# Scan of a Mamba-2 branch on ScalarE: order of the output copies, and one exponential per chunk instead of two

## What was changed

On ScalarE the three output copies of chunk c-4 go ahead of the squares of chunk c-1 instead of between squares, logarithm, exponential and scaled copies. The exponential of the decays of chunk c+2 becomes one instruction over both banks (2 x 384 columns) and stands between logarithm and exponential; the copy of the values goes ahead of the scaled copies. The signal of the decays is counted per chunk, and TensorE waits for it before it writes either bank of the next chunk.

```diff
--- before.py
+++ after.py
@@ -487,8 +487,8 @@
             def decays(l, c):
                 for hb in range(2):
                     n = 2 * c + hb
-                    if n >= 2:
-                        on.wait_ge(*dl_ok.at(l, n - 2))
+                    if c >= 1:
+                        on.wait_ge(*dl_ok.at(l, c - 1))
                     pe.matmul(ps[n % 2][:, 0:384], lhsT=RW["Dl"][0:66, c * 128:(c + 1) * 128],
                               rhs=RW["Dr"][0:66, hb * 384:(hb + 1) * 384], start=True, stop=False)
                     pe.matmul(ps[n % 2][:, 0:384], lhsT=ident_b, rhs=negm3_b, start=False,
@@ -552,7 +552,7 @@
                         turn1(l, c - 3)
                     for kt in values_at(c):
                         values(kt)
-                on.wait_ge(*dl_ok.at(l, 31))
+                on.wait_ge(*dl_ok.at(l, 15))
                 scores_qk(l, 0)
                 values(15)
                 turn1(l, 13)
@@ -612,7 +612,7 @@
                         on.wait_ge(*c_dve.at(l, 3, "e"))
                     if i == 3:
                         decays(l, 1)
-                        on.wait_ge(*dl_ok.at(l, 3))
+                        on.wait_ge(*dl_ok.at(l, 1))
                     if i >= 6:
                         on.wait_ge(*cz_act.at(l, i - 6))
                     for kc in range(8):
@@ -819,15 +819,14 @@
                 act.activation(out=d, in_=d, func=AF.Ln, bias=1.0).then_inc(*dt_act.did(l))
 
             def decays(l, c):
-                for hb in range(2):
-                    n = 2 * c + hb
-                    on.wait_ge(*dm_mm.at(l, n))
-                    if c == 1 and hb == 0:
-                        on.wait_ge(*c_dve.at(l, 3, "kv"))
-                    if c >= 2:
-                        on.wait_ge(*mt_ok.at(l, c - 2))
-                    act.activation(out=MY["dL%d" % (c % 2)][:, hb * 384:(hb + 1) * 384], in_=ps[n % 2][:, 0:384],
-                                   func=AF.Exp).then_inc(*dl_ok.did(l, n))
+                on.wait_ge(*dm_mm.at(l, 2 * c + 1))
+                if c == 1:
+                    on.wait_ge(*c_dve.at(l, 3, "kv"))
+                if c >= 2:
+                    on.wait_ge(*mt_ok.at(l, c - 2))
+                act.activation(out=MY["dL%d" % (c % 2)].rearrange("p (b n) -> p b n", b=2),
+                               in_=psa[:, 0:1024].rearrange("p (b n) -> p b n", b=2)[:, :, 0:384],
+                               func=AF.Exp).then_inc(*dl_ok.did(l, c))
 
             def probs(l, p):
                 w = P[p][2]
@@ -843,6 +842,9 @@
             def ssd(l):
                 for c in range(19):
                     k = c - 1
+                    if 0 <= c - 4 < 16:
+                        for j in range(3):
+                            out(l, c - 4, j)
                     if 0 <= k < 16:
                         y = XS(k)
                         ms, rs = SM["ms"][:, 2 * k:2 * k + 2], SM["rs"][:, 2 * k:2 * k + 2]
@@ -850,31 +852,25 @@
                         for g in range(2):
                             act.activation(out=SM["junk%d" % g], in_=y[:, g * 192:(g + 1) * 192], func=AF.Square,
                                            accum_out=ms[:, g:g + 1]).then_inc(*gn_act.did(l, k, "ms", g))
-                    if 0 <= c - 4 < 16:
-                        out(l, c - 4, 0)
                     if 0 <= k < 16:
                         on.wait_ge(*gn_act.at(l, k, "ms", 1))
                         act.activation(out=rs, in_=ms, func=AF.Ln, scale=1.0 / 192.0, bias=1e-5).then_inc(*gn_act.did(l, k, "ln"))
-                    if 0 <= c - 4 < 16:
-                        out(l, c - 4, 1)
+                    if c + 2 < 16:
+                        decays(l, c + 2)
                     if 0 <= k < 16:
                         on.wait_ge(*gn_act.at(l, k, "ln"))
                         act.activation(out=rs, in_=rs, func=AF.Exp, scale=-0.5).then_inc(*gn_act.did(l, k, "rs"))
-                    if 0 <= c - 4 < 16:
-                        out(l, c - 4, 2)
-                    if 0 <= k < 16:
-                        on.wait_ge(*gn_act.at(l, k, "rs"))
-                        for g in range(2):
-                            act.activation(out=y[:, g * 192:(g + 1) * 192], in_=y[:, g * 192:(g + 1) * 192], func=AF.Copy,
-                                           scale=rs[:, g:g + 1]).then_inc(*(gn_act.did(l, k) if g else gn_act.did(l, k, 0)))
-                    if c + 2 < 16:
-                        decays(l, c + 2)
                     for kt in values_at(c) if c < 17 else []:
                         on.wait_ge(*v_mm.at(l, kt))
                         if kt == 10:
                             on.wait_ge(*ssd_mm.at(l, 10, "diag"))
                         act.activation(out=V(kt).rearrange("p (h e) -> p h e", e=66)[:, :, 0:64],
                                        in_=ps[2][:, 0:384].rearrange("p (h e) -> p h e", e=64), func=AF.Copy).then_inc(*v_act.did(l, kt))
+                    if 0 <= k < 16:
+                        on.wait_ge(*gn_act.at(l, k, "rs"))
+                        for g in range(2):
+                            act.activation(out=y[:, g * 192:(g + 1) * 192], in_=y[:, g * 192:(g + 1) * 192], func=AF.Copy,
+                                           scale=rs[:, g:g + 1]).then_inc(*(gn_act.did(l, k) if g else gn_act.did(l, k, 0)))
                     if c in (16, 17):
                         probs(l, c - 16)
 
@@ -1071,7 +1067,7 @@
                 dve.tensor_scalar(out=neg, in0=pos, scalar1=-1.0, scalar2=None, op0=ALU.mult).then_inc(*dt_dve.did(l, "neg"))
 
             def decayed(l, c):
-                on.wait_ge(*dl_ok.at(l, 2 * c + 1))
+                on.wait_ge(*dl_ok.at(l, c))
                 on.wait_ge(*cb_mm.at(l, c))
                 dve.tensor_tensor(out=MY["MT%d" % (c % 2)].rearrange("p (g r l) -> p g r l", g=2, r=3),
                                   in0=ps[4][:, 0:256].rearrange("p (g l) -> p g l", g=2).unsqueeze(2).to_broadcast([128, 2, 3, 128]),
```

## What the kernel has to compute

```python
def ssd_chunked(xh, dt, a, bh, ch):
    ...
    a_cs = jnp.cumsum(la, axis=-1)
    scores = jnp.einsum('bclhn,bcshn->bhcls', cc, bc) * segsum_exp(a_cs)
    y_diag = jnp.einsum('bhcls,bcshp->bclhp', scores, xd)
    decay_states = jnp.exp(a_cs[..., -1:] - a_cs)
    states = jnp.einsum('bclhn,bhcl,bclhp->bchpn', bc, decay_states, xd)
    ...
    y_off = jnp.einsum('bclhn,bchpn,bhcl->bclhp', cc, prev, jnp.exp(a_cs))
    return (y_diag + y_off).reshape(b, s, h, p)

def ssd_branch(...):
    ...
    y = ssd_chunked(xh, dt, a, bh, ch) + xh * d_skip.astype(f32)[:, None]
    y = y.reshape(b, s, D_SSD).astype(s_x.dtype)
    g = (y * jax.nn.silu(s_z)).reshape(b, s, SSD_GROUPS, D_SSD // SSD_GROUPS)
    g = rmsnorm(g, norm_g.reshape(SSD_GROUPS, D_SSD // SSD_GROUPS), SSD_NORM_EPS)
    return g.reshape(b, s, D_SSD)
```

## Where the time went without the edit

| quantity | value |
|---|---|
| time, median of 3 runs | 990.36 us |
| profiled execution | 991.88 us; span of the slowest core 990.3 us (cores 982.6 to 990.3) |
| busy, TensorE / ScalarE / VectorE / GpSimd | 828.8 / 601.0 / 573.3 / 174.8 us |
| scan of layer 0 | about 259 to 322 us of the span |
| scan, 274 to 298 us: busy ScalarE / VectorE / TensorE | 22.83 / 20.87 / 16.11 us, granted TensorE clock 0.79 |
| scan, 298 to 320 us: busy ScalarE / VectorE / TensorE | 18.79 / 16.43 / 14.01 us, granted TensorE clock 0.73 |

### One profiled run, no edit

One profiled execution on the slowest core, in us unless ns is written; L12 is line 12 of the kernel. 1 busy time (PEld: TensorE's weight loads), 2 busy tenths in 40 slices (PEclk: granted clock), 3 DMA queues, 4 the chain that ended last, 5 costly groups with the idle time before them and its releaser, 6 DMA issues.

```text
span 990.3 us, 17776 instructions; the slowest of 8 cores (982.6 to 990.3 us)
## 1 busy us (share of the span) xinstructions
PE 828.8 (84%) x5968; PEld 450.4 (45%) x5968; DVE 573.3 (58%) x894; ACT 601.0 (61%) x1118; POOL 174.8 (18%) x196
## 2 busy tenths in 40 slices
PE   1789889989765888889999988998977588887995
PEld 0344444534443555553445444553545355555442
DVE  0598746772786354533657474667278645553376
ACT  2652556764598888782432155675569888787333
POOL 1020000067465000001000000007756400000000
PEclk9999989999787999999999999999977799999998
DMA  8891202200000890008661120220000096000045
GB/s 177 247 132 29 33 1 38 32 23 1 1 1 1 160 268 2 2 2 164 183 149 14 21 32 1 39 33 22 1 1 1 1 207 220 2 1 2 1 152 189
DMA packets 46210, 63.99 MB, mean 65 GB/s; under 512 B 5318, under 2 KB 25338, under 8 KB 46042
## 3 DMA queue, kind: packets, MB, share of 16 engines
q1 hardware_dynamic: 25034, 43.52, 14.0%
q0 software_dynamic: 20224, 18.99, 13.4%
q10 hardware_dynamic: 864, 0.35, 0.1%
HBM read 64.74 MB, written 17.45 MB: 83 GB/s over the span
## 4 chain that ended last, share of the span: by engine, by line
PE 57%; ACT 17%; DVE 11%; issue 9%; POOL 2%; DMA 2%; SPq 0%; DVEq 0%; ACTq 0%; POOLq 0%
PE psa L367 19%; PE psa L715 11%; ACT xn_sb L835 6%; PE psa L654 5%; PE psa L619 4%; PE psa L483 4%; ACT ring L835 3%; PE psa L386 2%; DMA xT_sb<-xT 2%; PE psa L642 2%; PE psa L375 2%; DVE scr_sb L1026 2%; PE psa L637 1%; PE psa L674 1%; DVE ring L1183 1%
## 5 line engine op out<-in xcount | busy, mean ns | idle before, releaser
L367 PE MATMUL psa<-xn_sb,ring 128*128 128x512 bf16 (+1 forms) x1112 | 255.4, 387 | 1.8 <-ACT scr_sb L788 1.8
L367 PEld LDWEIGHTS psa<-xn_sb,ring 128*128 128x128 bf16 (+1 forms) x1112 | 110.6, 100 | 135.4 <-issue 16.5
L835 ACT ACTIVATE xn_sb<-psa 128x1024 bf16<-128x1024 f32 (+2 forms) x160 | 139.4, 895 | 26.7 <-PE psa L654 20.3
L742 ACT ACTIVATE xn_sb<-xT_sb 128x512 bf16<-128x512 f32 x96 | 58.8, 627 | 100.6 <-DVE xT_sb L1237 85.5
L1026 DVE SCALAR_TENSOR_TENSOR scr_sb<-scr_sb,vec_sb 128x1024 f32<-128x1024 f32 x72 | 92.1, 1283 | 36.2 <-ACT scr_sb L788 30.8
L1271 POOL DMA_DIRECT2D ring<-w_in x14 | 12.5, 894 | 491.8 <-PE psa L367 229.0
L654 PE MATMUL psa<-xn_sb,scr_sb 128*128 128x512 bf16 x240 | 68.6, 356 | 13.9 <-ACT xn_sb L835 4.6
L835 ACT ACTIVATE ring<-psa 128x1024 bf16<-128x1024 f32 (+1 forms) x80 | 71.7, 896 | 12.5 <-PE psa L654 9.1
L654 PE MATMUL psa<-xn_sb,ring 128*128 128x512 bf16 x240 | 66.1, 345 | 13.9 <-ACT xn_sb L835 8.7
L1237 DVE TENSOR_TENSOR xT_sb<-xT_sb,psa 128x512 f32<-128x512 f32 x64 | 43.8, 684 | 57.0 <-PE psa L715 56.9
L983 DVE SCALAR_TENSOR_TENSOR xn_sb<-xT_sb,vec_sb,scr_sb 128x512 bf16<-128x512 f32 x64 | 43.8, 744 | 32.4 <-ACT scr_sb L751 32.4
(11 more groups left out here) (182 smaller groups left out, 1546.2 us busy)
## 6 DMA issues: line engine op xcount, KB each, us to landing
xT_sb<-xT SPq DMA_DIRECT2D x64, 256.0 KB, 13.3
x1T<-xT_sb SPq DMA_DIRECT2D x32, 256.0 KB, 4.1
xT_sb<-x1T SPq DMA_DIRECT2D x32, 256.0 KB, 12.8
outT<-xT_sb SPq DMA_DIRECT2D x32, 256.0 KB, 2.3
ring<-w_in POOLq DMA_DIRECT2D x6, 1024.0 KB, 17.1
ring<-w_in POOLq DMA_DIRECT2D x6, 768.0 KB, 7.4
ring<-w_out POOLq DMA_DIRECT2D x2, 1024.0 KB, 18.6
scr_sb<-w_out POOLq DMA_DIRECT2D x4, 512.0 KB, 27.8
```

The costliest lines, as they stand in the source:

```text
L367: ins = pe.matmul(ps[psi][0:m, :], lhsT=W(s, kc, c0, m), rhs=XN(tb, kc), start=kc == 0, stop=kc == 7)
L742: act.activation(out=XN(tb, c), in_=XT(c, tb * 512, 512), func=AF.Square).then_inc(*sq_ok.did(n, tb, c))
L835: act.activation(out=PT(p)[:, 0:w], in_=psa[:, (p % 2) * 1024:(p % 2) * 1024 + w], func=AF.Exp, scale=scale).then_inc(*p_act.did(l, p))
```

## Forecast, written ahead of the run

A loop through all engines was taken to bound the scan at 3.83 us a chunk; 4.2 us from the chunks and 1.2 us at the scan ends make 5.4 us, giving 985.0 us, range 981.3 to 988.8.

## On the chip

The edit saved 0.5% of the run time.

The kernel takes 985.85 us (median of 5 runs) where it took 990.36 us: 4.5 us less. The ratio of undisturbed runs is 0.995, with a 95% interval of 0.9933 to 0.9966. Some executions on this chip are longer because all cores of a die show a lower granted clock; all ratios here leave them out.

A forecast was written before the change was run, and what follows sets the result against it.

The forecast's parts named there:

- a loop through all engines: In the scan, a chain through all engines sets the end at 3.83 us a chunk; early copies release TensorE about 1.7 us earlier.
- The wait for the copy: TensorE's turn waits 16.7 us in 12 chunks for ScalarE's third output copy; not all of it comes back.
- The two limits: In the scan, ScalarE's work at about 3.5 us a chunk, and the VectorE-TensorE loop at 3.4 us at full clock.
- mixture of clocks: The scan runs at both TensorE clocks, low (loop 3.88 us) and full (3.4), so about 3.67 us a chunk.
- a little: In ScalarE's step, what the logarithm, now right behind the squares, gives back of the saving; no figure given.
- The chunk: Each scan chunk takes about 3.67 us, a gain of 0.16 us x 13 chunks x 2 layers = 4.2 us.
- The end of the scan: Copies leave the way from last squares to first attention probabilities, saving about 0.6 us x 2 = 1.2 us.
- The merge of the exponentials: In ScalarE's step, one exponential for two, 0.86 us together before, should save about 0.1 us.

## Looking back

### Why the prediction was right, and which of its terms were off

The forecast was 985.0 us (981.3 to 988.8), from 5.4 us of gain in and behind the scans. Measured were 985.85 us, and 4.38 us of gain there. The direction and the mechanism held: a loop through all engines that the early copies open. The terms did not all hold, and that their errors partly cancel was luck.

**The main cause.** Before the change TensorE's turn of a chunk stood in front of the next chunk's matmuls and waited for an output copy that ScalarE made behind squares of a later y, and these waited for GpSimd and y. On core 3, at full clock, this loop took 7.29 us for two chunks, and y came 3.65 us apart. With the copies first, TensorE is released ahead of the squares, and y comes 3.50 us apart, at the pace of VectorE with TensorE. The squares show that the loop is open: before, they started 0.09 us after GpSimd's signal in 15 of 16 chunks; after, up to 1.37 us after it. In the mean of 8 cores the scans fell from 53.14 and 53.44 us to 50.41 and 50.79 us from y of chunk 1 to y of chunk 15. Up to the first probabilities the open loop is worth 1.4 us a scan at full clock, 2.8 of the 4.38 us; the rest lies in scans in which the granted clock was partly low before (0.84 to 0.90 in their middle) and was low less often after.

That this pays depends on the rest of the new order. With the copies moved alone, ScalarE's step grew from 3.65 to 4.07 us, because logarithm, exponential and scaled copies then stood 0.3 us apart with nothing between them, and the kernel took 996.39 us, 0.56% more than before. With the decays between logarithm and exponential and the values ahead of the scaled copies, the step stayed at 3.66 us. The merged exponential is not what carries the gain: alone, at its old place, it changed nothing to the good (993.55 us, ratio 1.0016), and the new order without it still gained 3.80 of the 4.38 us in the scans (that kernel took 989.32 us; where it lost the rest stands under the merge of the exponentials).

**The wait for the copy is not the gain.** The prediction said that of the 16.7 us that TensorE waits for the copy in layer 0 only a part comes back, since two limits stand close behind: ScalarE's own step, and the pace of VectorE with TensorE. Right: y's time there fell by 2.73 us. After the change TensorE still waits 9.8 us for the copy, beside the way of y.

**The two limits, in the wrong order.** ScalarE was put at about 3.5 us a step, VectorE with TensorE at 3.4 us at full clock and 3.67 at the mixture of clocks that was expected, so ScalarE was to be the faster. Measured were 3.66 and 3.50 us. ScalarE's step was mis-sized on three counts. Its base, 3.58 us of work, was read as the step less 0.15 us of named idle time; but squares that need not wait start 0.37 us behind the start of the copy of the values (0.50 us long), that is 0.13 us before its end, so about 3.45 us is the better estimate. The merged exponential was to save about 0.1 us; its successor starts 0.70 us behind it, against 0.74 for two before. And the logarithm starts 0.32 us after the read of the squares' sum has started, where the copy that stood there started 0.10 us after it: 0.22 us lost, not "a little". Together 3.45 - 0.04 + 0.22 = 3.63 us, an estimate close to the 3.66 measured.

**The chunk.** Predicted were 3.67 us a chunk; in the mean it was 50.41 / 14 = 3.60 us in layer 0. The low clock was taken over from the slowest core, 0.82 from 278 to 306 us. Four of the eight cores had 1.00 there already before the change, and after it all had 0.94 or more. A scan that had full clock before gained 1.4 us up to the first probabilities, one that had the low clock up to 3 us. The prediction had no term for a clock that changes, and why it rose was not tested.

**The end of the scan, with the wrong sign.** The copies were to leave the way from the last squares to the first probabilities, -1.2 us in both layers together. The time from the last y to the first probabilities became 1.00 us longer instead. This is the term that failed, and on core 3 both of its halves can be read, before and then after (squares of chunk 15 and first probabilities):

```profile
314.22 0.36 ACT L851 ACTIVATE yT_sb<-xT_sb 128x192 bf16<-128x192 f32 x1 [0.43 <-POOL xT_sb L1331]
316.92 0.92 ACT L835 ACTIVATE xn_sb<-psa 128x896 bf16<-128x896 f32 x1
```

```profile
315.51 0.37 ACT L853 ACTIVATE yT_sb<-xT_sb 128x192 bf16<-128x192 f32 x1
318.14 0.91 ACT L834 ACTIVATE xn_sb<-psa 128x896 bf16<-128x896 f32 x1
```

The way itself went only from 2.70 to 2.63 us, for the copies had stood in the gaps between the small steps. And ScalarE, slower than y, arrives at the last squares with a backlog: they start 4.01 us after the last y where it was 3.24 us. With logarithm and exponential left out for the first 13 chunks, which makes ScalarE faster than y, that stretch fell from 6.58 and 6.30 to 5.59 and 5.60 us while y kept its pace. So the backlog is shown. The end came out 2.2 us worse than predicted and the chunks 1.2 us better (5.38 us where 4.2 were predicted); so the chunks made good about half of the end, and the stretches outside the scans gave another 0.5 us. That is why the total was met.

**The merge of the exponentials** was counted for its length alone. Splitting it again, at its new place, cost 0.5 to 0.6 us in the two scans, but 2.2 and 2.9 us between them, where the granted TensorE clock stayed at half for 6.8 us instead of 3.4 us at one wait and fell a second time later. The prediction had no term for that, and the cause is not settled: with two exponentials at the old place 3 of 16 cores had the longer fall, at the new place 15 of 16. Against the kernel before it is no gain: the stretch between the scans took 407.10 us then and 407.78 after.

The Trainium skill, "ScalarE: Activation LUTs", section "What ACT_TABLE_LOAD costs", gives an ACTIVATE with immediate operands 186 ns and 0.833 ns for each element, and an overlap of about 93 ns between neighbours; by it one exponential for two saves an estimated 186 - 93 = 93 ns. The durations agree roughly (811 ns measured for 768 columns, 826 estimated), the saving less so: 40 to 70 ns here (0.70 against 0.74 us to the next start, 3.66 against 3.73 us in the step), since neighbours of 384 columns overlap by 487 - 370 = 117 ns in the trace of the kernel before.

Not tried: the new places of decays and values with the copies left between the small steps, which would say what the order is worth without the early release; and any run that keeps TensorE's clock up in the old order, which would say what the clock alone is worth.

### What to carry to other kernels

A wait for an engine that is nearly full is removed by moving what is waited for to the front of that engine's step; look then at what had been standing in the gaps between its dependent instructions, and put other work there, or the step grows by what the moved work had hidden (here 0.4 us of 3.65). A wait can be too short to be named in the rows: compare the start of the step with the end of what releases it, over all steps (here 0.09 us in each step before the change, growing to 1.37 us once the loop was open). When two engines run free of each other, compare their paces: the slower one collects a backlog, and the price stands at the end of the stage, where no wait of the steady state shows it. Split the trace at events of the program and take the mean over cores, since a maximum over cores moves by several us with things far from the change.

### What the runs showed of the hardware

- On ScalarE two dependent two-column instructions start 0.30 us apart with nothing between them (copies moved alone). With a 128-column copy between them, in the kernel before, the copy starts 0.09 us after the first and the second 0.25 us after the copy: 0.34 us with the copy's work done. The logarithm starts 0.32 us after the start of the accumulator read that it depends on.
- One exponential over two PSUM banks (2 x 384 columns) takes 811 ns, two of one bank 487 ns each, yet the next instruction starts only 0.04 to 0.05 us earlier (0.70 against 0.74 and 0.75 us).
- Near the end of a wait of 4 us TensorE's granted clock fell to half, 1.2 GHz. It came back to 2.4 GHz after 3.4 us on 15 of 16 cores of one kernel and after 6.8 us on 15 of 16 cores of the other, with the same instructions on TensorE. Each core with the longer fall had another of 3.4 us later. Together this was worth 2.2 to 2.9 us in the mean.
